# Two seams of a hybrid encoder kernel: expert selection by token block, a root on GpSimd, x put into the banks by transposes

**Profile.** How to read it: one execution, slowest core, us unless ns; L and a number is a source line. 1 busy time by engine, 2 the same in 40 slices (tenths; PEclk the granted TensorE clock), 3 DMA queues, 4 the chain that set the end, 5 groups by cost and what they waited for, 6 DMA issues and landing times.

```text
span 1254.4 us, 20440 instructions
## 1 busy us (share of the span) xinstructions
PE 989.9 (79%) x8851; PEld 604.1 (48%) x8851; DVE 334.3 (27%) x994; ACT 178.6 (14%) x391; POOL 18.3 (1%) x20
## 2 busy tenths in 40 slices
PE   9999999756666666767999999999757666666766
PEld 6667565424242433333888775465424233333333
DVE  4895351101010101102657553241101010100101
ACT  2315130000000000001324561030000000000000
POOL 0121000000000000000000000000000000000000
PEclk9999999979798888888999999999979898888888
DMA  9931599999999999999944536679999999999998
GB/s 378 419 136 67 226 389 426 433 427 436 425 435 426 436 427 434 429 432 422 422 177 168 185 151 281 255 288 428 430 429 437 424 434 427 438 427 432 429 434 332
DMA packets 27742, 458.89 MB, mean 366 GB/s; under 512 B 3088, under 2 KB 3888, under 8 KB 6448
## 3 DMA queue, kind: packets, MB, share of 16 engines
q1 hardware_dynamic: 26496, 453.99, 86.0%
q10 hardware_dynamic: 1200, 4.23, 1.0%
HBM read 457.13 MB, written 1.08 MB: 365 GB/s over the span
## 4 chain that ended last, share of the span: by engine, by line
PE 66%; another core or an unknown queue 16%; DMA 8%; DVE 3%; issue 1%; ACT 1%; SPq 0%; DVEq 0%
PE bank L715 23%; PE bank L823 11%; PE bank L734 9%; DMA extra<-in_moe_pairs 8%; PE bank L746 5%; PE bank L929 4%; PE bank L687 4%; PE bank L621 2%; PE bank L722 2%; PE bank L445 1%; PE bank L888 1%; PE bank L584 1%; PE bank L666 1%; PE bank L653 1%
## 5 line engine op out<-in xcount | busy, mean ns | idle before, releaser
L715 PE MATMUL bank<-ring,xT 128*32 128x256 f32 x3072 | 239.3, 465 | 137.9 <-DMA ring<-in_moe_pairs 137.9
L715 PEld LDWEIGHTS bank<-ring,xT 128*32 128x32 f32 x3072 | 105.8, 127 | 246.5 <-DMA ring<-in_moe_pairs 152.9
L823 PE MATMUL bank<-h,ring 128*128 128x256 f32 x576 | 130.3, 382 | 0.0
L734 PE MATMUL bank<-extra,gates_ 128*32 128x256 f32 x1536 | 96.6, 396 | 40.2 <-DMA extra<-in_moe_lone 32.6
L823 PEld LDWEIGHTS bank<-h,ring 128*128 128x128 f32 x576 | 107.3, 190 | 16.9 <-issue 3.4
L715 PE MATMUL bank<-extra,xT 128*32 128x256 f32 x1024 | 79.3, 458 | 40.8 <-DMA extra<-in_moe_pairs 40.8
L1611 DVE COPY gates_<-bank 128x128 f32<-128x128 f32 x64 | 18.7, 292 | 290.3 <-PE bank L722 290.3
L734 PEld LDWEIGHTS bank<-extra,gates_ 128*32 128x32 f32 x1536 | 50.6, 113 | 78.5 <-DMA extra<-in_moe_lone 42.6
L1101 ACT ACTIVATE hT<-bank 128x128 f32<-128x128 f32 x64 | 17.7, 277 | 481.0 <-PE bank L715 481.0
L746 PE MATMUL bank<-xT,gates_ 128*128 128x256 f32 x256 | 69.0, 401 | 3.8 <-DVE xT L1614 2.2
L715 PEld LDWEIGHTS bank<-extra,xT 128*32 128x32 f32 x1024 | 34.1, 125 | 77.1 <-DMA extra<-in_moe_pairs 46.9
(11 more groups left out here) (316 smaller groups left out, 901.7 us busy)
## 6 DMA issues: line engine op xcount, KB each, us to landing
ring<-in_moe_pairs SPq DMA_DIRECT2D x36, 4096.0 KB, 52.5
extra<-in_moe_lone SPq DMA_DIRECT2D x48, 2048.0 KB, 54.7
ring<-in_moe_pairs SPq DMA_DIRECT2D x24, 2048.0 KB, 10.4
extra<-in_moe_pairs SPq DMA_DIRECT2D x12, 4096.0 KB, 52.4
ring<-in_moe_lone SPq DMA_DIRECT2D x16, 2048.0 KB, 56.2
ring<-in_od_in_units SPq DMA_DIRECT2D x10, 2048.0 KB, 26.2
extra<-in_moe_pairs SPq DMA_DIRECT2D x8, 2048.0 KB, 17.4
ring<-in_ev_in_units SPq DMA_DIRECT2D x5, 2048.0 KB, 26.7
```

The costliest lines, as they stand in the source:

```text
L715: last = mm(bank[4 + e % 2][32 * j:32 * j + 32, 0:256], xT[:, 4 * part + k, CAP * e:CAP * e + CAP], w[:, k, :, 256 * (j // 2) + j % 2:256 ...
L734: last = mm(bank[6 + q % 2][32 * e:32 * e + 32, 256 * (q // 2):256 * (q // 2) + 256], heT[:, e, CAP * j:CAP * j + CAP], w[:, e, j, :], sta ...
L823: last = mm(o, w[:, k, P * q:P * q + P], (h2 if u else hT)[:, k, :], start=(k == 0), stop=(k == KT - 1))
```

**Old kernel.**

| what | before |
|---|---|
| median of 3 runs | 1255.37 us (1255.13 to 1255.4) |
| the profiled execution's own time | 1256.22 us |
| its span | 1254.4 us |
| TensorE busy, share of the span | 989.9 us, 79% |
| VectorE busy | 334.3 us, 27% |
| ScalarE busy | 178.6 us, 14% |
| GpSimd busy | 18.3 us, 1% |
| read from HBM | 457.13 MB, 365 GB/s over the span |
| idle before the up products (L715), ended by weight loads into the ring | 137.9 us |

**Reference program.**

```python
def rmsnorm(x, g):
    y = xf * lax.rsqrt(jnp.mean(xf * xf, axis=-1, keepdims=True) + EPS)
    return (y * g.astype(jnp.float32)).astype(x.dtype)

def hier_moe(h, wg, bg, we, be, w1, w3, w2):
    t = h.reshape(-1, D)
    gprob = jax.nn.softmax((t @ wg).astype(jnp.float32) + bg.astype(jnp.float32), axis=-1)
    gval, gidx = lax.top_k(gprob, 1)
    elog = ((t @ we).astype(jnp.float32) + be.astype(jnp.float32)).reshape(T, MOE_GROUPS, MOE_PER_GROUP)
    elog = jnp.take_along_axis(elog, gidx[:, :, None], axis=1)[:, 0]
    eprob = jax.nn.softmax(elog, axis=-1)
    ev, ei = lax.top_k(eprob, MOE_TOPK)
    ev = ev / jnp.sum(ev, axis=-1, keepdims=True)
    weight = gval * ev
    ...
    for e in range(MOE_EXPERTS):
        he = jax.nn.silu(t @ w1[e]) * (t @ w3[e])
        y = y + gate[:, e:e + 1] * (he @ w2[e]).astype(jnp.float32)
    return y.reshape(B, S, D).astype(h.dtype)

    # in each layer
    h = rmsnorm(x, ffn_norm[layer])
    x = x + hier_moe(h, moe_wg[layer], ...)
```

**Change tried.** Selection runs once for each token block, so that the first block's starts when its own logits are there; `rt_ps` and `rt_sel` count blocks. The second block's root moves from VectorE to GpSimd, with every step waiting for the one before. Instead of four products of the identity with x, sixteen transposes of hT's 128x128 parts (the turned x) put x into the banks, between the rank products of the first block and those of the second. xn is written in natural column order, and the up weights and the norm's gain are packed on the host in that order. The buffer over x waits for the routers instead of for `fold`.

```diff
@@ sync
-                        sp.wait_ge(fold, layer + 1)
+                        sp.wait_ge(rt_ps, 2 * layer + 2)
@@ tensor, moe
-                        last = mm(bank[4][:, 36 * t:36 * t + 36], hT[:, k, P * t:P * t + P], wr[:, layer, k, :], start=(k == 0), stop=(k == KT - 1))
-                    if t and h:
+                        last = mm(bank[4 + t][:, P * t:P * t + 36], hT[:, k, P * t:P * t + P], wr[:, layer, k, :], start=(k == 0), stop=(k == KT - 1))
+                    if h:
                         last.then_inc(rt_ps, 1)
...
-                def keep_x(a):
-                    return mm(bank[a][:, :], ident, x[:, a // 2, 512 * (a % 2):512 * (a % 2) + 512], start=True, stop=False)
+                pe.wait_ge(rt_sel, 2 * layer + 1)
+                mm(bank[7][:, 0:32], strict, chosen[:, 0, 0, :], start=True, stop=True)
+                mm(bank[7][:, 32:64], ones[:, 0:P], chosen[:, 0, 0, :], start=True, stop=False)
+                mm(bank[4][:, 64:96], ones[:, 0:P], chosen[:, 0, 0, :], start=True, stop=False)
                 for a in range(4):
-                    last = keep_x(a)
-                last.then_inc(fold, 1)
-                pe.wait_ge(rt_sel, layer + 1)
-                (six rank products, into banks 5 and 4)
+                    for j in range(4):
+                        mm(bank[a][:, P * j:P * j + P], hT[:, 4 * (a % 2) + j, P * (a // 2):P * (a // 2) + P], ident, is_transpose=True,
+                           start=(j == 0), stop=False)
+                pe.wait_ge(rt_sel, 2 * layer + 2)
+                mm(bank[7][:, 32:64], strict, chosen[:, 0, 1, :], start=False, stop=True).then_inc(rk_ps, 1)
+                mm(bank[4][:, 64:96], ones[:, 0:P], chosen[:, 0, 1, :], start=False, stop=True).then_inc(rk_ps, 1)
@@ scalar, moe
-                    fn(xn[:, t, :].rearrange("a (k p) -> a k p", p=P), x[:, t, :].rearrange("a (p k) -> a k p", p=P), ACT.Copy,
-                       scale=st[:, 8 + t:9 + t]).then_inc(xn_ok, 1)
+                    fn(xn[:, t, :], x[:, t, :], ACT.Copy, scale=st[:, 8 + t:9 + t]).then_inc(xn_ok, 1)
@@ gpsimd
+            def late_root(n):
+                c = lambda m: st[:, m:m + 1]
+                bits = st[:, :].bitcast(i32)
+                y, t, u = c(7), c(32), c(33)
+                pool.wait_ge(sq_ok, HT_SQ[n] + 2)
+                pc.link(g.tensor_scalar(c(3), c(12), 1.0 / D, EPS, ALU.mult, ALU.add))
+                pool.wait_ge(sq_ok, HT_SQ[n] + 3)
+                pc.link(g.tensor_scalar(c(3), c(13), 1.0 / D, c(3), ALU.mult, ALU.add))
+                pc.link(g.tensor_scalar(bits[:, 7:8], bits[:, 3:4], -0.5, 1597463007.0, ALU.mult, ALU.add))
+                for r in range(2):
+                    pc.link(g.tensor_scalar(t, y, y, c(3), ALU.mult, ALU.mult))
+                    pc.link(g.tensor_scalar(u, t, 0.375, -1.25, ALU.mult, ALU.add))
+                    pc.link(g.tensor_scalar(u, t, u, 1.875, ALU.mult, ALU.add))
+                    if r == 0:
+                        pc.link(g.tensor_scalar(y, y, u, None, ALU.mult))
+                g.tensor_scalar(c(9), y, u, None, ALU.mult).then_inc(rms_ok, 1)
+            for n in (1, 2):
+                late_root(n)
@@ vector, moe
-                (five memsets, the second block's root, the selection of both blocks, pairwise)
+                ch.link(v_.memset(padded, NEG))
+                def select(t):
+                    dve.wait_ge(rt_ps, 2 * layer + t + 1)
+                    dve.wait_ge(rms_ok, 2 * layer + t + 1)
+                    logits = bank[4 + t][:, P * t:P * t + 36]
+                    ch.link(stt(gp[:, t, 8:12], logits[:, 0:4], st[:, 8 + t:9 + t], br[:, layer, 0:4], ALU.mult, ALU.add))
+                    ch.put(v_.max(m8[:, 0, t, :], gp[:, t, :]))
+                    ch.link(stt(el[:, t, :], logits[:, 4:36], st[:, 8 + t:9 + t], br[:, layer, 4:36], ALU.mult, ALU.add))
+                    ch.link(v_.tensor_copy(fill[:, 0, t, 0:1], m8[:, 0, t, 0:1]))
+                    ch.link(v_.match_replace(gr[:, t, :], fill[:, 0, t, :], gp[:, t, :], MARK))
+                    ch.link(stt(ep[:, t, 8:40].rearrange("p (g e) -> p g e", g=4), bc(gr[:, t, 8:12].unsqueeze(2), [P, 4, 8]), NEG,
+                                el[:, t, :].rearrange("p (g e) -> p g e", g=4), ALU.add, ALU.min))
+                    ch.link(v_.max(m8[:, 1, t, :], ep[:, t, :]))
+                    ch.link(v_.tensor_copy(fill[:, 1, t, 0:2], m8[:, 1, t, 0:2]))
+                    ch.link(v_.match_replace(er[:, t, :], fill[:, 1, t, :], ep[:, t, :], MARK))
+                    ts(chosen[:, 0, t, :], er[:, t, 8:40], MARK, None, ALU.is_equal).then_inc(rt_sel, 1)
+                select(0)
+                select(1)
@@ host: expert_units, small_rows
-        ups[:, :, :, :, :, i] = w.reshape(layers, NGROUPS, GROUP, P, 2, 2048).transpose(0, 1, 2, 4, 3, 5)
+        ups[:, :, :, :, :, i] = w.reshape(layers, NGROUPS, GROUP, 2, 4, P, FF).transpose(0, 1, 2, 3, 5, 4, 6).reshape(ups.shape[:5] + (2048,))
-    small[:, S_FG:S_WR] = w["ffn_norm"].reshape(2, P, KT).transpose(1, 0, 2).reshape(P, 16)
+    small[:, S_FG:S_WR] = w["ffn_norm"].reshape(2, KT, P).transpose(2, 0, 1).reshape(P, 16)
```

More of the change, by code:

```diff
@@ L252, in place @@
             return early[:, c0:c0 + n].rearrange(spec, **dict(zip(names, shape)))
-        lg, gp, gr = place(0, NT, 36), place(72, NT, 16), place(104, NT, 16)
-        ep, er = place(136, NT, 40), place(216, NT, 40)
-        m8, arg, g4 = place(296, 4, NT, 8), place(360, NT, 36), place(432, NT, 4)
+        padded = early[:, 0:144]
+        gp, ep, fill = place(0, NT, 16), place(32, NT, 40), place(112, 2, NT, 8)
+        gr, er, el = place(144, NT, 16), place(176, NT, 40), place(256, NT, 32)
+        m8, arg = place(320, 2, NT, 8), place(360, NT, 36)
         chosen = place(440, 2, NT, 32)
@@ L267, in build @@
         used = [sem(f"used{l}") for l in range(2)]
+        pch = sem("pch")
         rw_ok, xn_ok, hT_ps, hT_v, hT_a = (sem(n) for n in ("rw_ok", "xn_ok", "hT_ps", "hT_v", "hT_a"))
@@ L292, in build @@
             ("gt_ok", "sq_in", "yt_ok", "sa_ps", "sa_ok", "sb_ps", "sb_ok", "o_ps", "al_ex"))
-        rt_ps, rt_in, rt_ex, rt_sel, rk_ps, rt_ok, lg_ok, ga_ok, fold, acc = (sem(n) for n in
-            ("rt_ps", "rt_in", "rt_ex", "rt_sel", "rk_ps", "rt_ok", "lg_ok", "ga_ok", "fold", "acc"))
+        rt_ps, rt_in, rt_ex, rt_sel, rk_ps, rt_ok, ga_ok, acc = (sem(n) for n in
+            ("rt_ps", "rt_in", "rt_ex", "rt_sel", "rk_ps", "rt_ok", "ga_ok", "acc"))
         names = ("s_ok", "pg_ok", "ga_ps", "xt_ok", "pt_ps", "pt_ok", "si_ok", "he_ok", "ht_ps", "ht_ok", "yv_ok", "ya_ok")
@@ L1253, in _ @@
                 g.tensor_tensor(e_[:, :, 1, :], b_[:, :, 1, :], ref, ALU.subtract).then_inc(ex_in, 1)
+            pc = Chain(pool, pch)
+            def late_root(n):
[16 more added lines that the diff above has]
+                late_root(n)
         @block.vector
@@ L1521, in moe @@
                 v_.tensor_copy(hT[:, 0:4, P:2 * P], bank[HT_BANK[n] + 2][:, :].rearrange("p (k t) -> p k t", k=4)).then_inc(hT_v, 1)
[L1522 to L1533, removed]
-                for t in range(NT):
-                    stt(lg[:, t, :], bank[4][:, 36 * t:36 * t + 36], st[:, 8 + t:9 + t], br[:, layer, :], ALU.mult, ALU.add).then_inc(lg_ok, 1)
-                dve.wait_ge(lg_ok, 2 * layer + 2)
-                ch.link(v_.tensor_copy(gp[:, :, 8:12], lg[:, :, 0:4]))
@@ L1562, in moe @@
+                select(0)
+                select(1)
+                for t in range(NT):
+                    ch.put(ts(arg[:, t, 0:4], gp[:, t, 8:12], m8[:, 0, t, 0:1], None, ALU.subtract))
+                    ts(arg[:, t, 4:36], ep[:, t, 8:40], m8[:, 1, t, 0:1], None, ALU.subtract).then_inc(rt_in, 1)
+                dve.wait_ge(rt_sel, 2 * layer + 2)
                 dve.wait_ge(rk_ps, 2 * layer + 1)
                 rk = kept[:, 1, :, :]
-                stt(rk, bank[5][:, 0:64].rearrange("p (a e) -> p a e", a=2), 1.0, chosen[:, 0, :, :], ALU.add, ALU.mult).then_inc(ga_ok, 1)
+                stt(rk, bank[7][:, 0:64].rearrange("p (a e) -> p a e", a=2), 1.0, chosen[:, 0, :, :], ALU.add, ALU.mult).then_inc(ga_ok, 1)
```

**Forecast.** Expert steps were taken as bound by weight traffic, the seams as serial. Two seams at 1.65 us gave 3.3 us, less a little for traffic already running: 3 us, so 1252.3 us, range 1250.5 to 1255.6.

**After the run.** The edit hardly moved the run time (+0.14%).

The changed kernel took 1258.16 us (median of 20 runs, 1255.76 to 1259.58) against 1256.21 us for the kernel before, measured beside it (1254.97 to 1256.95): ratio 1.0014, interval 1.0008 to 1.0020. That is 2 us slower where 3 us faster was forecast. The profiled execution took 1256.42 us, near the low end of that spread, so it shows only a part of the loss.

What follows compares the result with a forecast made beforehand.

Steps and rivals of the forecast that it cites:

- the gain: At each seam, the gather was to start near 169.55 us in place of 171.21, about 1.65 us earlier.
- the transposes that put x into the banks: Between the rank products: sixteen at 0.11 us each, 1.8 us in all, from 166.5 to 168.3, staying hidden.
- the root on GpSimd: Second block's root: ten dependent steps after 163.63 us, 0.25 us each, ending near 166.1, just in time.
- strongest counter-case: GpSimd root at 0.5 us a step: gather 0.8 us later per seam, kernel 1257 us; chance of slower 0.10.
- The first selection: VectorE, block one: ten linked operations, about 2.25 us, starting by about 163.9 and done near 166.15.
- From the end of the second selection to the gather: At the seam: selection done near 168.4 us, one rank product before the matrix, gather near 169.55; 1.15 us.
- The straight copy of x: At the seam: shorter than the strided copy's 2.16 us, freeing x's buffer earlier.
- a dip of the traffic at 170 us: Weight transfers at the first seam: x's buffer, freed earlier, was to fill this dip; no separate size given.
- a seam's shift reaches the end in full: Both seams: transfers go on as much earlier as the gather, 2 x 1.65 = 3.3 us, less a little.

**Why the prediction was wrong.**

The prediction was 1252.3 us, 3 us faster than the 1255.37 us of three earlier runs; measured side by side the kernel became 2 us slower, 1258.16 us against 1256.21. Two of its steps failed. One cancelled the gain, the other made the loss. Both lie in the seams, the two stretches between a mixer and the gather, the product that fetches the rows of the first expert step.

**The main cause of the loss: the transposes that put x into the banks, which the prediction called hidden.** It priced sixteen of them at 0.11 us each, all under the second selection. Price and place were right (1.94 us for sixteen, done 0.8 us before the ranks could start). The step that failed is that nothing else was charged for taking out the four big products in that place. With the big products put back alone, the changed kernel took 1256.01 us (ratio 0.9999 in place of 1.0014). With the transposes alone, the kernel before took 1259.47 us (1.0025), and 1258.26 us (1.0018) when the load over x (the weight load into the buffer that lies over x) was also held to its old time; so the loss doesn't need the earlier load.

The way by which they cost time is, as far as the profiles show, TensorE's clock. The four big products kept TensorE at work for 3.5 us while VectorE selected. With transposes there, the granted clock fell to 0.50 in 5 of 12 seams in six profiled executions, and in none of 6 seams in three executions without them. Each fall lengthened the work next to it: in the changed kernel's profile the gather and the up products behind it took 1.6 us more, and behind the longest fall the first weights were loaded again 2.85 us later than before the change. With the same sixteen instructions as full products the clock held and the kernel took 1257.13 us (1.0006), but that interval, 0.9997 to 1.0015, overlaps that of the transposes. So the transposes are shown as the cause, and the clock as their way is supported but not shown. The seams are few: if every one of the 18 were equally likely to show a fall, all five would be among the twelve in about one case in eleven (an estimate from these counts).

The Trainium skill, "TensorE: Matmul & The Clock Gate", section "Part 4: PE-mode transpose", states that transposes don't count as TensorE work for the clock the way products do. The traces agree as far as they go: in two executions the clock fell while the transposes ran, and sixteen took 3.57 and 3.58 us in place of 1.95. In seven of the twelve seams with transposes it held.

**The step that cancelled the gain: the root on GpSimd, at 0.25 us a step, "just in time".** The ten steps took from 163.84 to 167.31 us, 0.35 us each: 0.19 to 0.34 us for the operation and 0.08 to 0.12 us up to the next. They also began 0.2 us after the last square sum, which the prediction didn't charge. So the root ended 1.2 us later than forecast; on VectorE, in the kernel before, it had ended at 166.00 us, just as the routers did. The second selection started 1.27 us after both its logits and VectorE were ready, and the gather came 0.15 us earlier in place of 1.65. With four of the ten steps left out the gather came at 170.14 us and the kernel took 1255.45 us, 0.9990 of the time before, transposes and all.

The prediction named a slow root as its strongest counter-case, but at 0.5 us a step, with a gather 0.8 us later and a kernel of 1257 us. That this lies near the measured 1258.16 us is luck: the true size of a step only used the gain up, and the loss came from the transposes.

The Trainium skill, "GPSIMD Engine Reference", section 3.1, names two software dispatch stages for a GpSimd instruction where VectorE has one. The trace agrees in direction: in the kernel before, the linked steps of VectorE's root, on one column too, start 0.18 to 0.25 us apart, and those on GpSimd 0.29 to 0.42.

**Smaller terms.** The first selection was estimated at 2.25 us and took 2.24. From the end of the second selection to the gather it took 1.41 us in place of the 1.15 in the sum: 0.26 us mis-sized. Together with the 1.25 us by which the second selection ended late, that is the whole difference between 1.65 and 0.15. The straight copy of x took 1.15 us in place of 2.16, as forecast, but it did not free x's buffer earlier: it waited for the root until 167.35 us and ended at 168.50, while the strided copy of the kernel before had ended at 168.19. The load over x, issued at 168.52 right behind it, came earlier than the 169.61 of before because it no longer waits for the products with x. It was forecast to fill a dip of the traffic at 170 us; it did, and the transfers ran dry at 175 us in its place (66 GB/s), because the next buffer comes free only with the first up products. The idea that a seam's shift reaches the end in full isn't borne out in each execution. With the shorter root the first weights were loaded again 1.04 us earlier and the span was 0.9 us shorter. But in the changed kernel's profile they came 1.42 us later at the first seam, 0.20 us later at the second, and the span was 0.2 us longer.

**What stays open.** That falls of the clock make up the whole 2 us isn't shown, and one run speaks against it. With filler products, one behind each four transposes and three behind the ranks, the kernel still took 1258.27 us, though its one profile shows full clock in both seams and no time lost there; the 1.7 us by which that execution's span was longer than before came behind the second seam. In the kernel before with the transposes alone, the profiled execution had one fall and took 1257.15 us, 2.3 us less than the median of that run. How often and how long the clock falls in an execution that wasn't profiled isn't seen.

**What to carry to other kernels.**

Work that TensorE does while it waits for another engine may be what holds its clock; before cheap instructions replace long products in a serial stretch, ask what the granted clock will be when the critical products start. A chain of small dependent steps moved to an idle engine must be priced by that engine's own linked steps (0.35 us each here), not by a lone memset on it (0.10 us). Splitting a selection to overlap it gains only as much as the latest input of the second half allows.

**What the runs showed of the hardware.**

The time of a GpSimd operation on a single column (128x1) depended on its scalars: 192 ns with two constants, 265 to 284 ns with one scalar read from memory, 346 ns with two. From the groups of the kernel after (line, operation, count, busy us, mean ns, idle before):

```profile
L1267 POOL TENSOR_SCALAR st<-st 128x1 f32<-128x1 f32 x4 | 1.4, 346 | 0.4
L1269 POOL TENSOR_SCALAR st<-st 128x1 f32<-128x1 f32 x4 | 1.1, 265 | 0.4
L1268 POOL TENSOR_SCALAR st<-st 128x1 f32<-128x1 f32 x4 | 0.8, 192 | 0.4
```

A fall of the clock at a seam lasted about 3 us in the changed kernel, and 6 to 7 us in the kernel before with the transposes and the load over x held to its old time. Of the two like seams of one execution at most one showed a fall.
